# Chunk recurrence of an RWKV layer: G V of both chunks in pairs, U on two column halves, key norm along rows, new places

### Which function is being tuned?

```python
kk = hs(k * k_k)
kk = kk / jnp.maximum(jnp.sqrt(jnp.sum(kk * kk, -1, keepdims=True)), 1e-12)   # key norm
...
def step(S, inp):
    r_t, k_t, v_t, w_t, kk_t, a_t = inp
    Sk = jnp.einsum('bhvk,bhk->bhv', S, kk_t)
    S = (S * w_t[:, :, None, :] - Sk[..., None] * (kk_t * a_t)[:, :, None, :]
         + v_t[..., None] * k_t[:, :, None, :])
    return S, jnp.einsum('bhvk,bhk->bhv', S, r_t)
S_T, o = lax.scan(step, wkv0.astype(f32), (tm(r), tm(k), tm(v), tm(decay), tm(kk), tm(a)))
```

### What was edited?

G V of both chunks is issued first, alternating the chunks (and so the row halves), each chunk with a pair of banks of its own (6 and 7, 3 and 4) and a bank for the state's update (5, 2). U of the two heads of a pair goes to two column halves, the second into another bank. The squares of the keys are summed by a stationary 0/1 matrix `sel`, so that the sums lie with tokens along a row, and maximum and reciprocal run over 64 x 384; a product of 32 rows spreads them to the channels, and the copy to XU by ScalarE is gone. The sample tile keeps its old recurrence as `pe_cs`. Nearly every list in AT and AT0 is new.

```diff
@@ -213,7 +213,7 @@
         self.mp = new("mp", 64)
         self.mps = new("mps", 64)
         self.rm = new("rm", 384)
-        self.rms = new("rms", 384)
+        self.rms = new("rms", 192)
...
@@ -265,6 +265,8 @@
         self.P4 = new("P4", 143)
         self.Dd = new("Dd", 256)
         self.pc = new("pc", 136)
+        self.sel = new("sel", 160)
+        self.rs2 = new("rs2", 384)
         self.even_end = c[0]
         assert c[0] <= self.pers0, (c[0], self.pers0)
         g2 = self.col_of["uvm"]
...
@@ the new table of places: all lists but one are new; two pairs shown @@
-    "pe_b": (59.63, 63.79, 64.81, 64.81, 65.11, 66.21, 66.22, 66.22, 66.58),
-    "pe_c": (86.34, 86.66, 86.66, 90.70, 92.00, 92.96, 95.27, 95.34, 95.34, 96.56, 97.56, 97.56),
+    "pe_b": (62.49, 62.72, 62.72, 63.57, 65.42, 65.55, 66.37, 66.84, 67.01),
...
@@ -508,19 +510,22 @@
     yield
     q.wait_ge("kk2", i)
     b = K.ra.take(q, "ssk", (i,), ("mx", (i,)))
-    for j in range(6):
-        ins = e.matmul(K.ps[b][0:n, 2 * j:2 * j + 2], m.T5[:, j * n:(j + 1) * n], m.cols("hm"), start=True, stop=True)
+    for jj in range(3):
+        for hj in range(2):
+            j = 3 * hj + jj
+            ins = e.matmul(K.ps[b][32 * hj:32 * hj + 32, jj * n:(jj + 1) * n], m.sel[:, 128:160], m.T5[:, j * n:(j + 1) * n],
+                           start=True, stop=True)
     q.then_inc(ins, "ssk", i)
-    for hj in range(2):
-        yield
-        q.wait_ge("rsb", i)
-        b = K.ra.take(q, "bc", (i, hj), ("kkn", (i, hj)))
-        for jj in range(3):
-            j = 3 * hj + jj
-            ins = e.matmul(K.ps[b][:, jj * n:(jj + 1) * n],
-                           m.XU[0:n, j * 128:(j + 1) * 128], m.ident[0:n, 0:n],
+    yield
+    q.wait_ge("rsk", i)
+    bb = [K.ra.take(q, "bc", (i, hj), ("kkn", (i, hj))) for hj in range(2)]
+    for jj in range(3):
+        for hj in range(2):
+            rows = slice(32 * hj, 32 * hj + 32)
+            ins = e.matmul(K.ps[bb[hj]][:, jj * n:(jj + 1) * n], m.sel[rows, 0:128], m.rs2[rows, jj * n:(jj + 1) * n],
                            start=True, stop=True)
-        q.then_inc(ins, "bc", i, hj)
+            if jj == 2:
+                q.then_inc(ins, "bc", i, hj)
     yield
     q.wait_ge("pd", i)
     b = K.ra.take(q, "pm", (i,), ("yA", (i,)))
@@ -662,12 +667,6 @@
         q.wait_ge("S", i - 3, 1)
     ins = e.activation(K.pco(i), t3v[:, :, g.L], AF.Copy)
     q.then_inc(ins, "pc", i)
-    yield
-    q.wait_ge("rsk", i)
-    if i > 2:
-        q.wait_ge("o7", i - 2, 1)
-    rs3 = K.smc(RS2, 12, 0, n).unsqueeze(2).broadcast_to([n, 12, 64])
-    q.then_inc(e.activation(m.XU[0:n, :].rearrange("p (h x) -> p h x", x=64), rs3, AF.Copy), "rsb", i)
     yield
     q.wait_ge("pm", i)
     if i > 2:
...
@@ -865,10 +864,10 @@
     yield
     q.wait_ge("ssk", i)
     if i > 0:
-        q.wait_ge("rsb", i - 1)
-    q.then_inc(e.tensor_scalar(K.smc(MXC, 12, 0, n), K.bk("ssk", i)[0:n, 0:12], 1e-24, None, ALU.max), "mx", i)
+        q.wait_ge("bc", i - 1, 1)
+    q.then_inc(e.tensor_scalar(m.rs2[0:64, 0:3 * n], K.bk("ssk", i)[0:64, 0:3 * n], 1e-24, None, ALU.max), "mx", i)
     q.wait_ge("mx", i)
-    q.then_inc(e.reciprocal(K.smc(RS2, 12, 0, n), K.smc(MXC, 12, 0, n)), "rsk", i)
+    q.then_inc(e.reciprocal(m.rs2[0:64, 0:3 * n], m.rs2[0:64, 0:3 * n]), "rsk", i)
     yield
     q.wait_ge("s4", i)
     if i > 0:
@@ -1145,7 +1144,96 @@
     return half(1 - s), half(s)
 
 
+def c_bank(c, hp):
+
+    return (6 if c == 0 else 3) + hp
+
+
 def pe_c(q, K, i):
+    if GEO[i].sample:
+        yield from pe_cs(q, K)
+        return
+    g, m, e = GEO[i], K.m, q.e
+    ar = K.ar3(m.AR[i % 2])
+    V = m.V[i % 2]
+    G = [m.G[:, 1536 * s:1536 * s + 1536].rearrange("p (h x) -> p h x", x=128) for s in range(2)]
+    bt = [m.BKtm[:, (1 - s) * 768:(1 - s) * 768 + 768].rearrange("p (j x) -> p j x", x=128) for s in range(2)]
+    for x in range(2):
+        yield
+        if x == 0:
+            q.wait_ge("V", i, 0)
+            q.wait_ge("V", i, 1)
+            for s in range(2):
+                for r in range(2):
+                    q.wait_ge("G", i, s, r, 1)
+            q.wait_ge("LX", i, 5, 2)
+            q.wait_ge("LY", i, 5, 2)
+        for j in range(6):
+            for c, s in g.chunks:
+                hp = 1 - s if x == 0 else s
+                h = 2 * j + hp
+                ins = e.matmul(K.ps[c_bank(c, hp)][:, j * 64:j * 64 + 64], G[s][half(s), h, :], V[half(s), h * 64:h * 64 + 64],
+                               start=j == 0, stop=False, skip_group_check=True)
+                if x == 0 and j == 5:
+                    q.then_inc(ins, "gv", i, c)
+    for c, s in g.chunks:
+        xr, kr = c_rows(s)
+        orr = 0 if s == 0 else 64
+        yield
+        if c == 1:
+            q.wait_ge("U7", i, 0)
+        for j in range(6):
+            for hp in range(2):
+                h = 2 * j + hp
+                e.matmul(K.ps[5 if c == 0 else 2][half(hp), j * 64:j * 64 + 64], bt[s][kr, j, 64 * hp:64 * hp + 64],
+                         V[kr, h * 64:h * 64 + 64], start=j == 0, stop=False, skip_group_check=True)
+        yield
+        q.wait_ge("gv", i, c)
+        if c == 0:
+            q.wait_ge("S", i - 1, 1)
+        else:
+            q.wait_ge("S", i, 0)
+        for j in range(6):
+            for hp in range(2):
+                ins = e.matmul(K.ps[c_bank(c, hp)][:, j * 64:j * 64 + 64], ar[half(hp), j, 128 * s:128 * s + 128],
+                               m.Sst[half(hp), j * 64:j * 64 + 64], start=False, stop=False, skip_group_check=True)
+                if j == 5:
+                    q.then_inc(ins, "x%d" % (6 + hp), i, c)
+        yield
+        q.wait_ge("X6", i, c)
+        q.wait_ge("X7", i, c)
+        for j in range(6):
+            for hp in range(2):
+                h = 2 * j + hp
+                out = K.ps[c_bank(c, 0)][xr] if hp == 0 else K.ps[2 if c == 0 else 5][kr]
+                ins = e.matmul(out[:, j * 64:j * 64 + 64], m.SA[xr, 192 * h + 64:192 * h + 128],
+                               m.XU[xr, h * 64:h * 64 + 64], start=j == 0, stop=True, skip_group_check=True)
+                if j == 5:
+                    q.then_inc(ins, "u%d" % (6 + hp), i, c)
+        yield
+        q.wait_ge("U6", i, c)
+        q.wait_ge("U7", i, c)
+        for j in range(6):
+            for hp in range(2):
+                h = 2 * j + hp
+                ins = e.matmul(K.ps[5 if c == 0 else 2][half(hp), j * 64:j * 64 + 64], bt[s][xr, j, 64 * hp:64 * hp + 64],
+                               m.XU[xr, h * 64:h * 64 + 64], start=False, stop=True, skip_group_check=True)
+        q.then_inc(ins, "ds", i, c)
+        for hp in range(2):
+            yield
+            for j in range(6):
+                h = 2 * j + hp
+                ins = e.matmul(K.ps[c_bank(c, hp)][kr, j * 64:j * 64 + 64], G[s][xr, h, orr:orr + 64], m.XU[xr, h * 64:h * 64 + 64],
+                               start=False, stop=True, skip_group_check=True)
+            q.then_inc(ins, "o%d" % (6 + hp), i, c)
+    K.rb.k = 0
+    K.rb.back[2], K.rb.back[5] = ("S", (i, 1)), ("U7", (i, 1))
+    for c in range(2):
+        K.rb.back[c_bank(c, 0)], K.rb.back[c_bank(c, 1)] = ("O6", (i, c)), ("O7", (i, c))
+
+
+def pe_cs(q, K):
...
@@ -1258,11 +1310,9 @@
     for c, s in g.chunks:
         xr, kr = c_rows(s)
         xu = m.XU[xr, :].rearrange("p (j h x) -> p j h x", h=2, x=64)[:, :, 0, :]
-        pv = K.ps[6][:, 0:384].rearrange("p (j x) -> p j x", x=64)
+        pv = K.ps[6 if g.sample else c_bank(c, 0)][:, 0:384].rearrange("p (j x) -> p j x", x=64)
         yield
         q.wait_ge("x6", i, c)
-        if i + 1 < NT:
-            q.wait_ge("bc", i + 1, 1)
         q.then_inc(e.activation(xu, pv[xr], AF.Copy), "X6", i, c)
         yield
         q.wait_ge("u6", i, c)
@@ -1299,20 +1349,19 @@
     for c, s in g.chunks:
         xr, kr = c_rows(s)
         xu = m.XU[xr, :].rearrange("p (j h x) -> p j h x", h=2, x=64)[:, :, 1, :]
-        pv = K.ps[7][:, 0:384].rearrange("p (j x) -> p j x", x=64)
+        pv = K.ps[7 if g.sample else c_bank(c, 1)][:, 0:384].rearrange("p (j x) -> p j x", x=64)
+        uv = K.ps[2 if c == 0 else 5][kr, 0:384].rearrange("p (j x) -> p j x", x=64)
         yield
         q.wait_ge("x7", i, c)
-        if i + 1 < NT:
-            q.wait_ge("bc", i + 1, 1)
         q.then_inc(e.tensor_copy(xu, pv[xr]), "X7", i, c)
         yield
         q.wait_ge("u7", i, c)
-        q.then_inc(e.tensor_copy(xu, pv[xr]), "U7", i, c)
+        q.then_inc(e.tensor_copy(xu, pv[xr] if g.sample else uv), "U7", i, c)
         if not g.sample:
             yield
             q.wait_ge("ds", i, c)
             q.wait_ge("pc", i)
-            q.then_inc(e.tensor_tensor(m.Stmp[:, :], K.ps[5][:, 0:384], m.Sst[:, :], ALU.add), "sa", i, c)
+            q.then_inc(e.tensor_tensor(m.Stmp[:, :], K.ps[5 if c == 0 else 2][:, 0:384], m.Sst[:, :], ALU.add), "sa", i, c)
             q.wait_ge("sa", i, c)
```

(132 more changed lines are left out.)

### Where does the old version spend its time?

The page is one execution under the profiler, slowest core; times in us unless marked ns, Lnnn a source line. Parts: engine busy times, 40 slices in busy tenths (PEclk is TensorE's granted clock), DMA queues, the critical chain, the costliest instruction groups (busy, mean ns, idle before and its releaser), DMA issues.

```text
span 3183.4 us, 78599 instructions; the slowest of 8 cores (3089.9 to 3183.4 us)
## 1 busy us (share of the span) xinstructions
PE 2620.1 (82%) x32568; PEld 1859.6 (58%) x32568; DVE 1090.3 (34%) x1715; ACT 879.1 (28%) x1787; POOL 1072.4 (34%) x1253
## 2 busy tenths in 40 slices
PE   2778888999988889898857998994358873998998
PEld 2768777878877778787743444442235541444444
DVE  1254555554445555555310100100146651101111
ACT  1212333323223333332103212220145542222321
POOL 2353434443344444443014223240022222341431
PEclk7668787977789998887658999997678986999999
DMA  9212000000000000004018202129933246102011
GB/s 129 51 70 45 23 22 22 23 2 22 22 23 23 23 23 22 23 16 81 16 44 164 70 27 74 54 40 181 70 54 106 88 87 145 41 30 77 24 67 47
DMA packets 68270, 172.63 MB, mean 54 GB/s; under 512 B 31504, under 2 KB 33040, under 8 KB 62288
## 3 DMA queue, kind: packets, MB, share of 16 engines
q1 hardware_dynamic: 61440, 119.89, 15.4%
q0 software_dynamic: 6480, 47.71, 9.2%
HBM read 176.64 MB, written 38.65 MB: 68 GB/s over the span
## 4 chain that ended last, share of the span: by engine, by line
PE 66%; DVE 9%; issue 9%; DMA 6%; POOL 3%; SPq 3%; ACT 2%; another core or an unknown queue 1%; DVEq 0%; POOLq 0%; ACTq 0%
PE ps L1559 15%; PE ps L1572 14%; PE ps L1038 7%; PE ps L485 6%; PE ps L1172 3%; PE ps L1206 2%; PE ps L1215 2%; DMA xn<-xm 2%; PE ps L1419 2%; PE ps L1232 2%; PE ps L961 2%; PE ps L1185 1%; DMA EPs<-st_pool 1%; DVE xc L2101 1%
## 5 line engine op out<-in xcount | busy, mean ns | idle before, releaser
L1572 PE MATMUL ps<-w,act 128*128 128x512 bf16 (+1 forms) x2176 | 482.2, 383 | 1.3 <-POOL act L1684 1.3
L1559 PE MATMUL ps<-hTm,w 128*128 128x512 bf16 (+1 forms) x2560 | 469.1, 345 | 7.4 <-ACT rt L1606 2.8
L1684 POOL TENSOR_TENSOR act<-rt 128x512 bf16<-128x512 f32 (+1 forms) x320 | 287.0, 901 | 301.6 <-ACT rt L1606 300.9
L1559 PEld LDWEIGHTS ps<-hTm,w 128*128 128x128 bf16 x2560 | 220.2, 99 | 255.8 <-issue 16.4
L1572 PEld LDWEIGHTS ps<-w,act 128*128 128x128 bf16 (+1 forms) x2176 | 214.3, 99 | 254.7 <-issue 7.4
L1606 ACT ACTIVATE rt<-ps 128x512 f32<-128x512 f32 (+1 forms) x320 | 166.8, 522 | 419.0 <-PE ps L1559 389.9
L485 PE MATMUL ps<-hT,w_in 128*128 128x128 bf16 (+1 forms) x2992 | 216.1, 239 | 10.0 <-DMA w_in<-w_in_e 6.7
L1741 DVE SCALAR_TENSOR_TENSOR hm<-xn,sm,gff 128x1024 bf16<-128x1024 f32 (+1 forms) x34 | 43.6, 1282 | 495.2 <-POOL sm L1693 495.2
L485 PEld LDWEIGHTS ps<-hT,w_in 128*128 128x128 bf16 x2992 | 195.5, 110 | 22.1 <-issue 13.7
L1691 POOL TENSOR_SCALAR sm<-sm 128x1 f32<-128x1 f32 (+1 forms) x85 | 18.6, 219 | 529.2 <-ACT junkm L1624 212.9
L1038 PE MATMUL ps<-slotB 64*64 64x64 f32 (+1 forms) x3864 | 148.5, 259 | 41.8 <-DVE slotB L1137 30.8
(11 more groups left out here) (269 smaller groups left out, 5113.0 us busy)
## 6 DMA issues: line engine op xcount, KB each, us to landing
w<-ff_w POOLq DMA_DIRECT2D x32, 1024.0 KB, 30.5
xn<-xm SPq DMA_DIRECT2D x32, 512.0 KB, 5.5
xr<-xm SPq DMA_DIRECT2D x32, 512.0 KB, 4.4
xm<-xd SPq DMA_DIRECT2D x33, 256.0 KB, 3.9
...
```

What stands on the lines that cost most here:

```text
L1559: ins = e.matmul(K.ps[bank][:, 0:n], m.W1[l][:, o:o + 128], hT[:, k * 512:k * 512 + n], start=k == 0, stop=k == 7)
L1572: ins = e.matmul(K.ps[banks[hh]][0:b.n, :], m.act[:, f * 512 + x * 128:f * 512 + x * 128 + b.n], m.W2[l][:, f * 1024 + hh * 512:f * 1024 + ...
L1684: q.then_inc(e.tensor_tensor(m.act[:, f * 512:f * 512 + b.cols], rt, rt, ALU.mult), "act", l, k3)
```

### What were the times without the change?

| | |
|---|---|
| time, median of 3 (lowest to highest) | 3175.73 us (3170.63 to 3301.56) |
| the profiled execution's own time | 3184.96 us |
| its span on the slowest core, core 7 | 3183.4 us |
| span of the eight cores | 3089.9 to 3183.4 us |
| mean granted TensorE clock, core 7 | 0.841 |
| busy: PE, DVE, ACT, POOL | 2620.1, 1090.3, 879.1, 1072.4 us |
| chain that ended last: PE, DVE, issue | 66%, 9%, 9% |
| L1172 (G V), 320 to 1300 us | 528 records, 63.6 us busy, 0.0 idle before |
| L512 (squares of the keys summed) at 427.17 us | 12 records of 128x2, 1.68 us |
| TensorE idle before L502, waiting for ACT T, 320 to 1300 us | 23.0 us |

### What was predicted before the run?

The prediction took TensorE to set the pace in the recurrence. Direct savings of 98 us and 55 us from the clock summed to 153 us, giving 3023 us, with a range of 2940 to 3100 us.

### Did it help?

Change in run time: -4.6%.

| | before | changed |
|---|---|---|
| time, median (lowest to highest) | 3176.12 us (3170.63 to 3301.56), 4 runs | 3051.08 us (3026.18 to 3163.51), 4 runs |
| ratio of changed to before, 95% interval | | 0.9544 [0.9522, 0.9566] |
| the profiled execution's own time, and its span | 3184.96, 3183.4 us | 3030.99, 3029.5 us |
| busy PE, DVE, ACT, POOL | 2620.1, 1090.3, 879.1, 1072.4 us | 2414.4, 1154.6, 875.4, 1053.1 us |
| mean granted clock | 0.841 | 0.866 |

The time falls by 4.6%.

A forecast was written before the change was run, and what follows sets the result against it.

The forecast's parts named there:

- TensorE sets the pace, so that what it saves reaches the end: In the recurrence, TensorE busy 142.58 of 160 us: nearly all it saves on the sixteen prompt tiles reaches the end.
- G V from 5.8 to 2.8 us a tile: G V in the recurrence, paired over the chunks, was to reach the alternating rate: 3.0 us less a tile.
- U (the products from the solved matrix, now on two column halves) 1.9 us less: U in the recurrence: 1.3 us less in one chunk, half in the one at full clock, 1.9 us together.
- The clock gives a second saving, 55 us: In the recurrence, sparse single-half G V lets the clock fall; 110 us at stake, half counted, 55 us.
- counting only half: Clock saving in the recurrence: 55 of 110 us, as U and O G stay on one row half and TensorE awaits T.
- The key norm saves 1.2 us a tile: Key norm: its 12 two-column records, ACT broadcast and full-array copies should give 1.2 us, an estimate.
- the wide operations: Key norm on VectorE: two operations over 384 columns in place of 12, named as counting against the gain, no size given.
- The new places: The new order of all instructions, named as counting against the gain, with no size of its own.
- The sum: Whole kernel: 98 us direct plus 55 us of clock, 153 us saved, giving 3023 us.
- 98 us direct: Shorter products of G V, U and key norm in the recurrence: 6.1 us a tile over 16 tiles.
- The strongest way to the other side: Recurrence: TensorE waits for U and S copies, clock falls; 12 us more a tile, about 3270 us; slower by over 2% 0.03.

### Why was the prediction right, and where one step missed?

**The main cause.** The changed kernel is 4.6% faster (0.9544 [0.9522, 0.9566]) mostly because G V, the product of the within-chunk matrix with V, is issued with the two chunks, and so the two halves of TensorE's rows, in turn: the products take half the time, and the clock no longer falls behind them. With that alone set back the kernel took 3160.7 us for 3031.0. That is 130 of the 154 us between the two profiled executions, 114 of them within the layer. Against the kernel before, run beside each, it is less: the ratios 0.9892 and 0.9544 are 110 of 145 us apart, and as a median over the cores, the layer's last product with the state starts 112 of 145 us later. So about three quarters of the gain are this one order of issue. (The changes in U, key norm and places, set back one at a time, account for the rest of the layer: 32, -22 and 25 us. The whole times of these kernels add up to more than the gain, as the unchanged code behind the layer took 14 to 18 us longer in each of them, for which no cause was found.)

**TensorE sets the pace, so that what it saves reaches the end: held in the main.** It saved 11.3 us of work a tile (77.1 to 65.8), and the period, the time from one tile to the next, fell by 7.4 (86.1 to 78.7). The other 3.9 us became waits, most of them for the copies of the transposed keys (BKtm) by ScalarE and VectorE: 76.9 us in twelve tiles, where the kernel before had 0.6.

**G V from 5.8 to 2.8 us a tile, U (the products from the solved matrix, now on two column halves) 1.9 us less: held.** Measured 5.64 to 3.04, and 3.90 to 1.70. With U alone set back to one quadrant it took 3.08 us a tile for 1.70, so the column halves save 1.4 us with the clock at 1.00; the larger 2.2 contains the clock, and so did the forecast of 1.9, which had read one of its two chunks at 0.50. The Trainium skill ("TensorE: Matmul & The Clock Gate", Part 3, The mechanism) says that a weight load overlaps with matmuls in flight only where the row group differs. The trace agrees for G V: 48 records alternating row halves in 2.90 us, 24 on one half in 2.89. For U it does not carry over: alternating only the column halves, on the same rows, took 24 records from 1.61 to 0.92 us, and there the measurement decides. In both cases the PSUM banks alternate together with the halves. For the column halves the bank is not the reason, as V's part of the state's update alternates them within one bank and takes 0.92 us for 24 records too; for the row halves no run here separates the two.

**The clock gives a second saving, 55 us: right in kind, too small.** I held that G V on one row half lets the clock fall, from one chunk in which it was 1.00 during G V and 0.50 behind it. That chunk was not the rule: in twelve tiles of the kernel before, 13 of 24 products with the state ran at 0.50 (6 to 16 by core) and the others at or near full clock. The cause was right all the same. With G V set back alone the granted clock went from 1.00 to 0.50 within the run of products, and the first chunk's product with the state took 2.82 us for 1.55, in all twelve tiles of all eight cores; with the old order of the tiles' steps (the places) put into the changed kernel it did so in none. Over twelve tiles the products that the change leaves alone (with the state, update, output, projection, transposes, decay) took 6.4 us a tile less in the changed kernel, and the six levels of the triangular solve 0.7 us more: 5.7 us, where the prediction counted 3.4. G V accounts for about 3 of these in the kernel where it alone was set back; the rest went with the gaps and the order around them and was not separated. One reason that I gave for counting only half did not last: the wait for ScalarE's T fell from 23.0 to 4.0 us in twelve tiles. The same page of the Trainium skill, Part 1 (What's actually happening), says that the clock is set by how busy TensorE has been. The trace shows that the profile's busy share does not tell it: by its records TensorE was busy for 2.90 of 2.90 us in the stretch in which the clock fell.

**The key norm saves 1.2 us a tile: this step missed.** Its matrix products did get shorter (3.47 to 2.70 us a tile). But the reciprocal now runs over 64 x 384 in place of 128 x 12, 2.55 us for 0.23, and stands between VectorE's copies of G. What it moved on TensorE was a wait for VectorE's copies in the levels (slotA, 17.6 us in twelve tiles, 2.8 without the wide reciprocal) and the time of the levels themselves, the same products, 18.9 us a tile for 17.4. With the key norm alone set back the kernel took 3015.7 us, 15 us less than changed, with a period of 75.8 to 76.5 us on its eight cores for 77.5 to 78.7; with the reciprocal cut to 12 columns, and all products as changed, 3000.4 against 3028.6 us of the changed kernel beside it. The prediction named the wide operations and gave them no price: it is a cost of 28 us, against 19 us of saving forecast and about 13 (28 - 15) measured; within the layer the two are 31 and 22 us, which leaves 9.

**The new places: not priced, and they gave something.** With the old ones in the changed kernel it took 3067.5 us, 36 us more. The period of the prompt tiles was the same (78.4 and 78.7 us); 24.6 us lay at the start, where the sample tile and the first prompt tile overlap, and 17.7 us behind the layer, where their cause is open.

**The sum.** 98 us direct and 55 us of clock made 153; the profiled executions are 154 us apart. That they agree so closely is luck: in the twelve tiles the direct savings were 5.6 us a tile for 6.1 (with some clock in them) and the clock 5.7 for 3.4, less 3.9 us of new waits that no term held, which makes the 7.4; some 20 us at the start, which no term held either, and more than the period's share in the last tiles (33.8 us) made up for the waits.

The strongest way to the other side, that TensorE waits for the copies of U and S and the clock falls in these gaps, did not come about: the wait for S was 0.2 us in twelve tiles. Waits did rise, by 3.9 us a tile, a third of the 12 us that I had set for it, but for the transposed keys, ahead of the products within the chunk.
